# The feed-forward products with the weights held in the array: gate and up written with the hidden features on the partitions, in tiles of 512-wide and 256-wide products

## The chip, the core and the metric

The program runs on one core of a Trainium2 chip. The metric is the device time of one execution in microseconds (us); the kernel before takes 1625.7 us, the median of three runs.

## What is computed

Two blocks of two layers each work on one sequence of 256 tokens with 1024 features. The first block (two hybrid layers) isn't touched. In the second block each layer has two feed-forward parts, so there are four of them in the program (named f10, f20, f11, f21 in the code), and each computes

```python
def swiglu(h, w_gate, w_up, w_down):
    return (jax.nn.silu(h @ w_gate) * (h @ w_up)) @ w_down
...
x = x + 0.5 * swiglu(rms_norm(x, norm), w_gate, w_up, w_down)
```

with `h` 256 x 1024, `w_gate` and `w_up` 1024 x 2816 and `w_down` 2816 x 1024, all in float32.

## The kernel before

**Products.** Every float32 product is made of three products of a shorter format (fp32r): each operand is split into a high part and a rest, and high x high, high x rest and rest x high are summed in PSUM. ACT copies a weight block from its landing place in `ring` to `weights_high` and so rounds it (`split_until` of the ACT program); DVE subtracts that from the block and leaves the rest in place (`split_until` of the DVE program, L2036). The normalized, transposed activations stand as `xT_high` (`xh`) and `xT_rest` (`xl`), eight slices of 128 features x 256 tokens each.

**A feed-forward part** goes over its 2816 hidden features in 11 pairs of 256 (`PAIRS`, index `j`). The PE program `st_ffn` makes, for each pair:
- the gate and up products (`gate_up`), in two steps `z` of four slices each, since a weight block (4 slices of 256 gate and 256 up columns) is one landing. For each half `t` of the tokens a 128 x 128 piece of `xT` is loaded into the array and 512 weight columns are streamed past it, so a bank holds 128 tokens x (256 gate, 256 up). That is 48 products of 512 columns for a pair;
- between the two steps, four transposes of the pair before (`hidden_transposes`, L1250), which bring its hidden values from token rows to feature rows;
- the down products of the pair before (`down`): 24 products of 512 columns into four accumulators in banks 4 to 7.

The first pair of f10, f20 and f21 does its two token halves one after the other, with transposes of the norm between them. The last down products (pairs 9 and 10) stand behind the loop, with the transposes of pair 10 between them.

**What hangs on it.** ACT takes Silu of the gate half of a bank (`st_ffn`), DVE multiplies it by the up half (L2524), PE transposes, ACT rounds the transposed values to `hidden_high` (`hidden_high`), DVE makes `hidden_rest` (L2541). The queues of ACT and DVE are in the order of the text: in `st_ffn` of pair `j` the splits of the blocks g(j,1) and d(j-1), the high part and the rest of the hidden values of pair `j-1`, the split of g(j+1,0), then Silu and product of pair `j`. `weights_high` holds three blocks (`HIGHS`), so a split waits until PE has used the block three places earlier.

**Banks.** `group` gives a result the bank that was handed out longest ago, among banks 0 to 3 while the accumulators are open, and makes PE wait until its last reader is done (`frees=`). In f10 the norm of the memory tokens is worked in between: after pairs 5 to 8 PE makes four transposes (`norm_part`, L859) into one bank of the four.

Of the kernel before, what the change touches and what calls it, by code (L numbers as in the profile page):

```python
# [16 lines left out]
F32 = mybir.dt.float32  # L17
F32R = mybir.dt.float32r
U32 = mybir.dt.uint32
ALU = mybir.AluOpType  # L20
ACT = mybir.ActivationFunctionType
AX = mybir.AxisListType.X

P = 128
S = 256
NT = S // P
D = 1024
KD = D // P
# [324 lines left out]
def two_blocks(nc, w, out, old):  # L353
# [46 lines left out]
    with ctx:  # L400
# [7 lines left out]
        def at(key):  # L408

            return old.at[key] if old.at else ("counting", 1)  # L410

        def sb(name, shape, dtype=F32):
            return ctx.enter_context(nc.sbuf_tensor(name, shape, dtype))
# [9 lines left out]
        rest = sb("weights_rest", [P, RING, SLOT], F32R)  # L423
        small = sb("small", [P, 512])
        ARENA = 28464
        xh, xl = (sb(n, [P, KD, S], F32R) for n in ("xT_high", "xT_rest"))
        wh = sb("weights_high", [P, HIGHS, SLOT], F32R)
        over_raw = ExitStack()
        arena = over_raw.enter_context(nc.sbuf_tensor("arena", [P, ARENA], F32))
# [20 lines left out]
        top = [0]  # L450

        def view(*dims, at=None, parts=False):
            n = int(np.prod(dims))
            if at is None:
                at = top[0]
                top[0] += n
                assert top[0] <= ARENA, top[0]
            v = (arena_parts if parts else arena)[:, at:at + n]
            names = "abcd"[:len(dims)]
            if len(dims) > 1:  # L460
                v = v.rearrange(f"p ({' '.join(names)}) -> p {' '.join(names)}", **dict(zip(names[1:], dims[1:])))
            return v
# [55 lines left out]
        xs2 = view(NT, D)  # L518
        pb2 = view(2, 2, 2, S, at=0)
        pt2 = view(2, 2, 2, P)  # L520
        sq2 = view(2, 2, S)
        rn2 = view(2, 2, S)
        sg = view(2, 2, S)
# [236 lines left out]
        def _(eng):  # L760
# [7 lines left out]
            def group(key, among=None):  # L768

                among = [i for i in among or range(4 if acc_open[0] else 8) if i not in kept]  # L770
                b = min(among, key=lambda i: age[i])
                age[b] = clock[0]
                clock[0] += 1
                if use[b] is not None:
                    for read in old.freed.get(use[b], []):
                        pe.wait_ge(*read)
                    assert not old.at or use[b] in old.freed, use[b]
                use[b] = key
                new.bank[key] = b
                return PB[b]  # L780
# [445 lines left out]
            def gate_up(st, j, z, t, b, order):  # L1226
# [13 lines left out]
                if z or t:  # L1240
                    ins.then_inc(*pe.mark(*marks, **dict(used=key) if t else {}))

            def hidden_transposes(st, j):

                id = st[1]
                b = group((id, "hT", j))
                for t in range(NT):
                    pe.wait_ge(*at((id, "h32", j, t)))
                    for d in range(2):
                        ins = eng.transpose(b[:, d * S + t * P:d * S + t * P + P], sg[:, j % 2, t, d * P:d * P + P], ident)  # L1250
                ins.then_inc(*pe.mark((id, "hT", j)))

            def open_acc(st):
                for j in range(4):
                    group(("acc", st[1], j), among=[4 + j])
                acc_open[0] = True
# [35 lines left out]
            def st_ffn(st):  # L1292
                id, pairs = st[1], PAIRS
                _, _, begin, end = st
                st = ffn_of(st)
                if id in BY_TOKENS.values():
                    fresh[0] = None
                else:
                    need_xT(id)
                acc_open[0] = True  # L1300
                order = list(enumerate(SLICES))
                for j in range(begin, end):
                    b = [group((id, "gu", j, t)) for t in range(NT)]
                    if j == 0 and id in BY_TOKENS.values():
                        for z in range(2):
                            gate_up(st, j, z, 0, b[0], order[4 * z:4 * z + 4])
                        transposes(id, 1)
                        for z in range(2):
                            gate_up(st, j, z, 1, b[1], order[4 * z:4 * z + 4])
                    else:  # L1310
                        for z in range(2):
                            for t in range(NT):
                                gate_up(st, j, z, t, b[t], order[4 * z:4 * z + 4])
                            if j and z == 0:
                                hidden_transposes(st, j - 1)
                    if j == 1:
                        open_acc(st)
                    if j and j < pairs - 1:
                        down(st, j - 1, (0, 1), (0, 1), used=True)
                if end == pairs:  # L1320
                    down(st, pairs - 2, (0,), (0, 1))
                    hidden_transposes(st, pairs - 1)
                    down(st, pairs - 2, (1,), (0,))
                    down(st, pairs - 1, (0,), (0, 1))
                    down(st, pairs - 2, (1,), (1,), used=True)
                    down(st, pairs - 1, (1,), (0, 1), used=True)
                    acc_open[0] = False
                    if id in BY_TOKENS:
                        transposes(BY_TOKENS[id], 0)
# [142 lines left out]
        def _(eng):  # L1472
# [157 lines left out]
            def copy(dst, group, src, *keys, func=ACT.Copy, chain=False, **kw_):  # L1630
                ac.wait_ge(*at(group))
                A(dst, src, func, **kw_).then_inc(*ac.mark(*keys, frees=group))
                if chain:
                    ac.wait_ge(*ac.last())
# [224 lines left out]
            def st_ffn(st):  # L1859
                id = st[1]  # L1860
                _, _, begin, end = st
                st = ffn_of(st)
                for j in range(begin, end):
                    split_until(split_no[(st, "g", j, 0)] + 3)
                    if j:
                        hidden_high(st, j - 1)
                        split_until(split_no[(st, "g", j, 0)] + 4)
                    for t in range(NT):
                        g = (id, "gu", j, t)
                        copy(sg[:, j % 2, t, :], g, ps(g, 2, S)[:, 0, :], (id, "s", j, t), func=ACT.Silu)  # L1870
                if end == PAIRS:
                    n = split_no[(st, "d", PAIRS - 1)] + 1
                    split_until(n)
                    hidden_high(st, PAIRS - 1)
                    if id not in BY_TOKENS:
                        split_until(n + 2)

            def hidden_high(st, j):

                id = st[1]  # L1880
                if j >= 2:
                    ac.wait_ge(*at(("used", (st, "d", j - 2))))
                copy(hh[:, j % 2], (id, "hT", j), ps((id, "hT", j), 2, S), (id, "hh", j))

            def st_memke(st):
# [133 lines left out]
        def _(eng):  # L2019
# [491 lines left out]
            def st_ffn(st):  # L2511
                id = st[1]
                _, _, begin, end = st
                st = ffn_of(st)
                for j in range(begin, end):
                    split_until(split_no[(st, "g", j, 0)] + 3)
                    if j:
                        hidden_rest(id, j - 1)
                        split_until(split_no[(st, "g", j, 0)] + 4)
                    for t in range(NT):  # L2520
                        g = (id, "gu", j, t)
                        dv.wait_ge(*at((id, "s", j, t)))
                        h = sg[:, j % 2, t, :]
                        TTs(h, ps(g, 2, S)[:, 1, :], h, ALU.mult).then_inc(*dv.mark((id, "h32", j, t), frees=g))  # L2524
                if end == PAIRS:
                    n = split_no[(st, "d", PAIRS - 1)] + 1
                    split_until(n)
                    hidden_rest(id, PAIRS - 1)
                    if id in BY_TOKENS:
                        add_and_norm(st, BY_TOKENS[id])  # L2530
                        return
                    split_until(n + 1)
                    add_acc(st, 0.5)
                    if n < len(split):
                        split_until(n + 1, more=1)

            def hidden_rest(id, j):

                dv.wait_ge(*at((id, "hh", j)))
                g = (id, "hT", j)  # L2540
                TTs(hl[:, j % 2], ps(g, 2, S), hh[:, j % 2].bitcast(F32), ALU.subtract).then_inc(*dv.mark((id, "h", j), frees=g))  # L2541

# [250 lines left out]
```

## Time and profile before

| | |
|---|---|
| runs | 1625.54, 1625.7, 1626.99 us |
| the profiled execution: its time | 1628.02 us |
| the profiled execution: its span | 1626.2 us |
| mean granted clock of TensorE | 0.987 of 2.4 GHz |
| PE busy | 1568.9 us, 96% |
| PE weight loads busy (they overlap products) | 1356.9 us, 83% |
| DVE busy | 1031.5 us, 63% |
| ACT busy | 885.5 us, 54% |
| HBM read | 249.90 MB, 154 GB/s over the span |

The span runs from the first to the last instruction of the profiled execution; its time holds the start and end as well. PE is the engine of the products, PEld its weight loads, DVE VectorE, ACT ScalarE. The durations of products in the trace are modelled and overlap one another, so the cost of a product is read from the distance between the starts of two neighbours, not from its duration. In the trace's names `bank<-A,B` the operand that is streamed stands first and the one that is held in the array second.

### The profile page before, as it was taken

The page shows a single profiled execution, that of the slowest core. Times are in us where ns is not written, and L with a number is a line of the kernel's source. Part 1 is how long each engine was busy: PE and PEld are TensorE (multiplying, and loading weights), DVE is VectorE, ACT ScalarE, POOL GpSimd, SP SyncE. Part 2 cuts the span into 40 slices and gives each one's busy share as a digit, 9 for nine tenths or more (in the row PEclk, how much of TensorE's full clock was granted, in tenths as well). Part 3 has the DMA queues.
Part 4 walks back from the last instruction along what each step waited for, and adds up shares of the span by engine and source line. Part 5 has one row for each costly group of instructions (what it writes and reads, how often), then busy time and mean ns, then how long its engine had stood idle before and what let it go on. Part 6 is the DMA issues. An engine that isn't in the chain of part 4 may idle for free.

```text
span 1626.2 us, 24593 instructions
## 1 busy us (share of the span) xinstructions
PE 1568.9 (96%) x10174; PEld 1356.9 (83%) x10174; DVE 1031.5 (63%) x1599; ACT 885.5 (54%) x1413; POOL 67.4 (4%) x58
## 2 busy tenths in 40 slices
PE   7999999999999999999989999989999999899999
PEld 7999877989877788889987888878888888678887
DVE  6987675798764745555776655456555556764554
ACT  5886564696564645446446544445454446654442
POOL 0113000013100000000000000000000000000000
PEclk9999999999999999999999999999999999999999
DMA  7535224534324665555424565544655553256562
GB/s 233 182 97 168 82 91 150 181 119 136 94 76 143 202 212 181 182 179 181 132 79 130 181 192 190 188 131 152 211 182 182 188 173 112 71 171 192 181 186 99
DMA packets 203615, 252.55 MB, mean 155 GB/s; under 512 B 17136, under 2 KB 183280, under 8 KB 203376
## 3 DMA queue, kind: packets, MB, share of 16 engines
q1 hardware_dynamic: 203504, 250.97, 48.2%
q8 instruction: 81, 1.33, 0.3%
q14 instruction: 30, 0.25, 0.0%
HBM read 249.90 MB, written 1.05 MB: 154 GB/s over the span
## 4 chain that ended last, share of the span: by engine, by line
PE 86%; DVE 7%; ACT 4%; DMA 1%; issue 1%; SPq 0%; POOL 0%; DVEq 0%; POOLq 0%; ACTq 0%
PE bank L802 83%; ACT arena L1487 2%; DVE weights_rest L2036 2%; PE bank L1250 1%; DMA ring<-in_w_in 1%; ACT weights_high L1487 1%; PE bank L1184 1%; DVE xT_rest L2430 1%; DVE small L2358 0%; PE bank L859 0%; DVE arena L2184 0%; DVE x L2399 0%; DVE weights_rest_more L2036 0%; PE bank L839 0%; ACT L1482 0%
## 5 line engine op out<-in xcount | busy, mean ns | idle before, releaser
L2036 DVE TENSOR_TENSOR weights_rest<-ring,weights_high 128x1024 fp32r<-128x1024 f32 (+2 forms) x410 | 481.7, 1218 | 174.5 <-ACT weights_high L1487 172.8
L1487 ACT ACTIVATE weights_high<-ring 128x1024 fp32r<-128x1024 f32 (+2 forms) x410 | 398.6, 1025 | 133.5 <-PE bank L802 116.9
L802 PE MATMUL bank<-weights_high,xT_high 128*128 128x512 f32 (+1 forms) x864 | 330.6, 387 | 8.8 <-DVE xT_rest L2430 3.5
L802 PE MATMUL bank<-weights_high,xT_rest 128*128 128x512 f32 (+1 forms) x800 | 301.5, 377 | 0.0
L1487 ACT ACTIVATE arena<-bank 128x512 f32<-128x512 f32 (+5 forms) x316 | 143.1, 471 | 263.5 <-PE bank L802 252.2
L802 PE MATMUL bank<-xT_high,weights_high 128*128 128x256 f32 (+1 forms) x936 | 274.4, 293 | 5.6 <-DVE weights_rest L2036 2.9
L802 PE MATMUL bank<-xT_rest,weights_high 128*128 128x256 f32 (+1 forms) x936 | 267.5, 286 | 0.0
L802 PE MATMUL bank<-xT_high,weights_rest 128*128 128x256 f32 (+1 forms) x904 | 258.2, 286 | 0.0
L802 PE MATMUL bank<-weights_rest,xT_high 128*128 128x512 f32 (+1 forms) x680 | 256.4, 381 | 0.0
L802 PEld LDWEIGHTS bank<-weights_high,xT_high 128*128 128x128 f32 x864 | 162.6, 189 | 42.1 <-issue 5.0
L802 PEld LDWEIGHTS bank<-xT_high,weights_high 128*128 128x128 f32 (+1 forms) x936 | 180.6, 193 | 12.0 <-issue 6.0
L802 PEld LDWEIGHTS bank<-xT_rest,weights_high 128*128 128x128 f32 (+1 forms) x936 | 180.7, 193 | 1.7 <-issue 1.4
L802 PEld LDWEIGHTS bank<-xT_high,weights_rest 128*128 128x128 f32 (+1 forms) x904 | 174.3, 193 | 0.2
L802 PEld LDWEIGHTS bank<-weights_high,xT_rest 128*128 128x128 f32 x800 | 150.8, 189 | 26.5 <-issue 0.5
L802 PEld LDWEIGHTS bank<-weights_rest,xT_high 128*128 128x128 f32 x680 | 128.1, 188 | 24.9
L802 PE MATMUL bank<-arena 128*64 128x64 f32 (+5 forms) x2040 | 141.7, 258 | 7.5 <-ACT arena L1487 6.2
L802 PEld LDWEIGHTS bank<-arena 128*64 128x64 f32 (+2 forms) x2040 | 119.3, 156 | 28.3 <-issue 12.0
L802 PE MATMUL bank<-weights_high,arena_parts 128*128 128x512 f32 (+1 forms) x416 | 115.8, 382 | 2.3 <-DVE small L2363 2.3
L1487 ACT ACTIVATE hidden_high<-bank 128x512 fp32r<-128x512 f32 x44 | 26.3, 598 | 154.8 <-PE bank L1250 154.8
L2541 DVE TENSOR_TENSOR hidden_rest<-bank,hidden_high 128x512 fp32r<-128x512 f32 x44 | 30.4, 692 | 116.8 <-ACT hidden_high L1487 116.8
L2036 DVE TENSOR_TENSOR weights_rest_more<-ring_more,weights_high 128x1024 fp32r<-128x1024 f32 x68 | 81.0, 1231 | 33.7 <-ACT weights_high L1487 33.4
L802 PE MATMUL bank<-weights_high,hidden_high 128*128 128x512 f32 x352 | 100.1, 391 | 0.1
(187 smaller groups left out, 1944.9 us busy)
## 6 DMA issues: line engine op xcount, KB each, us to landing
ring<-in_w_in SPq DMA_DIRECT2D x36, 1024.0 KB, 5.2
ring<-in_ffn_w_gate SPq DMA_DIRECT2D x71, 512.0 KB, 4.0
ring<-in_ffn_w_up SPq DMA_DIRECT2D x71, 512.0 KB, 5.0
ring<-in_ffn_w_down SPq DMA_DIRECT2D x34, 1024.0 KB, 4.9
ring<-in_w_out SPq DMA_DIRECT2D x22, 1024.0 KB, 4.9
ring<-in_w_in_a SPq DMA_DIRECT2D x11, 1024.0 KB, 5.3
ring_more<-in_ffn_w_down SPq DMA_DIRECT2D x10, 1024.0 KB, 4.9
ring_more<-in_ffn_w_gate SPq DMA_DIRECT2D x17, 512.0 KB, 4.0
```

The lines of the kernel that those rows point to most:

```text
L802: return eng.matmul(o, a, b, start=first, stop=last)
L1184: ins = eng.transpose(b[:, c:c + P], pb[:, t, f, kt * P:kt * P + P], ident)
L1250: ins = eng.transpose(b[:, d * S + t * P:d * S + t * P + P], sg[:, j % 2, t, d * P:d * P + P], ident)
L1487: return eng.activation(dst, src, func, **kw_)
L2036: TTs(rest_slot(b)[:, part], raw_slot(b)[:, part], high_slot(key)[:, part].bitcast(F32), ALU.subtract).then_inc(*dv.mark(("rest", key, z)))
L2430: STT(out=xl[:, k, to], in0=src, scalar=g, in1=xh[:, k, to].bitcast(F32), op0=ALU.mult, op1=ALU.subtract).then_inc(*dv.mark(("xl", id, t, ...
L2541: TTs(hl[:, j % 2], ps(g, 2, S), hh[:, j % 2].bitcast(F32), ALU.subtract).then_inc(*dv.mark((id, "h", j), frees=g))
```

## The change

For all pairs but the first of each part, `gate_up_tiles` takes the place of `gate_up`. A 128 x 128 piece of the weights (input features x hidden features) is held in the array, and the tokens are streamed past it. `xT_high` and `xT_rest` become the two halves of one tensor `xT`, so that the high weights meet both parts of a slice in one product of 512 columns; the rest of the weights meets the high part alone, in a product of 256 columns. A pair has four tiles (gate and up for each half `f` of the 256 hidden features), each with its own bank, which holds 128 hidden features x (256 tokens of the products with x's high part, 256 of those with its rest). In step 0 each tile has four products of 512 columns and then four of 256; in step 1 four of 256 and then four of 512. DVE adds the two halves of a bank with a `tensor_reduce` over pairs (`both_halves`), for four tiles a pair; ACT takes Silu of the gate sum in place, DVE multiplies by the up sum. The values have the features on the partitions already, so pairs 1 to 10 have no transposes; `hidden_high` and `hidden_rest` read SBUF instead of a bank. The transposes of pair 0 stay, between the steps of pair 1.

```diff
@@ -423,7 +423,8 @@
-        xh, xl = (sb(n, [P, KD, S], F32R) for n in ("xT_high", "xT_rest"))
+        xT = sb("xT", [P, KD, 2, S], F32R)
+        xh, xl = xT[:, :, 0], xT[:, :, 1]
@@ -518,6 +519,7 @@
+        up = view(2, S, at=top[0])
@@ -1240,10 +1242,35 @@
+            def gate_up_tiles(st, j, z, banks, order):
+
+                id, key = st[1], (st, "g", j, z)
+                wv = landed(key)
+                for i in range(4):
+                    f, c = divmod(i, 2)
+                    if z == 0:
+                        banks.append(group((id, "tile", j, i)))
+                    b = banks[i]
+                    cols = slice(256 * c + P * f, 256 * c + P * f + P)
+                    both = b.rearrange("p (a b) -> p a b", a=2)
+                    widths = ("rest", "both") if z else ("both", "rest")
+                    for width in widths:
+                        for n, k in order:
+                            if k % 4 >= 2:
+                                second_half(key)
+                            if width == "both":
+                                ins = mm(both, wv[0][:, k % 4, cols], xT[:, k, :, :], n == 0, n == KD - 1)
+                            else:
+                                ins = mm(b[:, 0:S], wv[1][:, k % 4, cols], xh[:, k, :], False, False)
+                    if z:
+                        ins.then_inc(*pe.mark((id, "tile", j, i), **dict(used=key) if i == 3 else {}))
+                if not z:
+                    ins.then_inc(*pe.mark(used=key))
...
-                b = group((id, "hT", j))
+                b = group((id, "hT", j), among=range(4, 8))
@@ -1300,8 +1327,19 @@
                 for j in range(begin, end):
+                    if j:
+                        banks = []
+                        gate_up_tiles(st, j, 0, banks, order[0:4])
+                        if j == 1:
+                            hidden_transposes(st, 0)
+                        gate_up_tiles(st, j, 1, banks, order[4:8])
+                        if j == 1:
+                            open_acc(st)
+                        if j < pairs - 1:
+                            down(st, j - 1, (0, 1), (0, 1), used=True)
+                        continue
...
                     down(st, pairs - 2, (0,), (0, 1))
-                    hidden_transposes(st, pairs - 1)
                     down(st, pairs - 2, (1,), (0,))
@@ -1866,6 +1897,10 @@
+                        if j:
+                            ac.wait_ge(*at((id, "gate", j, t)))
+                            A(sg[:, j % 2, t, :], sg[:, j % 2, t, :], ACT.Silu).then_inc(*ac.mark((id, "s", j, t)))
+                            continue
@@ -1880,6 +1915,10 @@
+                if j:
+                    ac.wait_ge(*at((id, "h32", j, 1)))
+                    A(hh[:, j % 2], sg[:, j % 2], ACT.Copy).then_inc(*ac.mark((id, "hh", j)))
+                    return
@@ -2534,9 +2576,33 @@
+            def hidden_tiles(id, j):
+
+                def both_halves(dst, i, *keys):
+                    g = (id, "tile", j, i)
+                    v = ps(g, 2, S)
+                    dv.wait_ge(*at(g))
+                    eng.tensor_reduce(dst, v.rearrange("p a b -> p b a"), AX, ALU.add).then_inc(*dv.mark(*keys, frees=g))
+
+                def product(f):
+                    dv.wait_ge(*dv.last())
+                    dv.wait_ge(*at((id, "s", j, f)))
+                    h = sg[:, j % 2, f, :]
+                    TTs(h, up[:, f, :], h, ALU.mult).then_inc(*dv.mark((id, "h32", j, f)))
+
+                both_halves(sg[:, j % 2, 0, :], 0, (id, "gate", j, 0))
+                both_halves(up[:, 0, :], 1)
+                both_halves(sg[:, j % 2, 1, :], 2, (id, "gate", j, 1))
+                product(0)
+                both_halves(up[:, 1, :], 3)
+                product(1)
```

PE's order in one pair in the middle of f10. Before, the rows around the transposes between the two steps (`bank3` is the second token half, `bank1` the transposes, `bank2` the first token half again):

```order
L802 MATMUL bank3<-weights_high,xT_high 128x512
L802 MATMUL bank3<-weights_high,xT_rest 128x512
L802 MATMUL bank3<-weights_rest,xT_high 128x512
L1250 MATMUL bank1<-const,arena2 128x128 x4
L802 MATMUL bank2<-weights_high,xT_high 128x512
L802 MATMUL bank2<-weights_high,xT_rest 128x512
L802 MATMUL bank2<-weights_rest_more,xT_high 128x512
```

With the change, the end of step 0, step 1 and the first down products of such a pair (four banks, one for each tile):

```order
L804 MATMUL bank3<-xT,weights_high 128x512 x4
L804 MATMUL bank3<-xT,weights_rest 128x256 x4
L804 MATMUL bank1<-xT,weights_rest_more 128x256 x4
L804 MATMUL bank1<-xT,weights_high 128x512 x4
L804 MATMUL bank0<-xT,weights_rest_more 128x256 x4
L804 MATMUL bank0<-xT,weights_high 128x512 x4
L804 MATMUL bank2<-xT,weights_rest_more 128x256 x4
L804 MATMUL bank2<-xT,weights_high 128x512 x4
L804 MATMUL bank3<-xT,weights_rest_more 128x256 x4
L804 MATMUL bank3<-xT,weights_high 128x512 x4
L804 MATMUL bank4<-weights_high,hidden_high 128x512
```

The transposes are gone from between the steps, the streamed operand is now `xT`, and the products change their width 14 times in a pair.

DVE's order in a pair of f10, before (the splits of two blocks, the hidden rest of the pair before, the split of the next pair's first block, the two products of the pair):

```order
L2036 TENSOR_TENSOR weights_rest<-ring,weights_high 128x1024 x4
L2541 TENSOR_TENSOR hidden_rest<-bank,hidden_high 128x512
L2036 TENSOR_TENSOR weights_rest_more<-ring_more,weights_high 128x1024 x2
L2524 TENSOR_TENSOR arena<-bank,arena 128x256 x2
L2104 TENSOR_SCALAR arena<-arena,small 128x1024 x2
```

and with the change:

```order
L2075 TENSOR_TENSOR weights_rest<-ring,weights_high 128x1024 x4
L2604 TENSOR_TENSOR hidden_rest<-arena,hidden_high 128x512
L2075 TENSOR_TENSOR weights_rest_more<-ring_more,weights_high 128x1024 x2
L2585 TENSOR_REDUCE arena<-bank 128x256 x3
L2591 TENSOR_TENSOR arena<-arena 128x256
L2585 TENSOR_REDUCE arena<-bank 128x256
L2591 TENSOR_TENSOR arena<-arena 128x256
L2143 TENSOR_SCALAR arena<-arena,small 128x1024 x2
```

Four reductions are added for each pair, behind the split of the next pair's first block and ahead of everything of the next pair.

## Rows read from the trace of the kernel before

**Rows 1.** The page: engines' busy time, and the chain that ended last by engine.
```profile
PE 1568.9 (96%) x10174; PEld 1356.9 (83%) x10174; DVE 1031.5 (63%) x1599; ACT 885.5 (54%) x1413; POOL 67.4 (4%) x58
...
PE 86%; DVE 7%; ACT 4%; DMA 1%; issue 1%; SPq 0%; POOL 0%; DVEq 0%; POOLq 0%; ACTq 0%
```
**Rows 2.** The chain in order of time, in f20: start, duration (us), what.
```profile
906.20 16.36 PE bank L802 x72
922.56 0.44 PE bank L1250 x4
923.00 16.37 PE bank L802 x72
```
**Rows 3.** PE's timeline, one pair of f10: start, duration (us), line, instruction.
```profile
604.10 0.39 PE L802 MATMUL bank<-weights_high,xT_high 128*128 128x512 f32 x1
...
609.32 0.39 PE L802 MATMUL bank<-weights_rest,xT_high 128*128 128x512 f32 x1
609.55 0.60 PE L1250 MATMUL bank<-const,arena 128*128 128x128 f32 x4
609.90 0.48 PE L802 MATMUL bank<-weights_high,xT_high 128*128 128x512 f32 x1
610.22 0.40 PE L802 MATMUL bank<-weights_high,xT_rest 128*128 128x512 f32 x1
...
615.48 1.07 PE L802 MATMUL bank<-weights_high,hidden_high 128*128 128x512 f32 x4
```
**Rows 4.** PE's timeline, projections of the first block: a run of 95 products, weights held.
```profile
338.74 0.28 PE L802 MATMUL bank<-xT_rest,weights_high 128*128 128x256 f32 x1
...
350.02 0.28 PE L802 MATMUL bank<-xT_high,weights_rest 128*128 128x256 f32 x1
```
**Rows 5.** PE's timeline, end of f10: last 512-wide products, then 256-wide ones.
```profile
729.46 0.39 PE L802 MATMUL bank<-weights_high,hidden_rest 128*128 128x512 f32 x1
729.69 0.39 PE L802 MATMUL bank<-weights_rest,hidden_high 128*128 128x512 f32 x1
729.92 0.28 PE L802 MATMUL bank<-arena_parts,weights_high 128*128 128x256 f32 x1
...
730.15 0.28 PE L802 MATMUL bank<-arena_parts,weights_rest 128*128 128x256 f32 x1
```
**Rows 6.** PE's timeline, last down products of f10 with pair 10's transposes.
```profile
718.23 0.62 PE L802 MATMUL bank<-weights_high,hidden_high 128*128 128x512 f32 x2
...
720.95 0.60 PE L1250 MATMUL bank<-const,arena 128*128 128x128 f32 x4
...
722.96 0.50 PE L802 MATMUL bank<-weights_high,hidden_high 128*128 128x512 f32 x1
...
725.84 0.61 PE L802 MATMUL bank<-weights_high,hidden_high 128*128 128x512 f32 x2
```
**Rows 7.** DVE's timeline, one pair of f20; in brackets idle time and its end.
```profile
929.89 2.36 DVE L2036 TENSOR_TENSOR weights_rest<-ring,weights_high 128x1024 fp32r<-128x1024 f32 x2 [0.52 <-ACT weights_high L1487]
935.06 2.36 DVE L2036 TENSOR_TENSOR weights_rest<-ring,weights_high 128x1024 fp32r<-128x1024 f32 x2 [2.81 <-ACT weights_high L1487]
940.48 0.69 DVE L2541 TENSOR_TENSOR hidden_rest<-bank,hidden_high 128x512 fp32r<-128x512 f32 x1 [3.06 <-ACT hidden_high L1487]
941.42 2.36 DVE L2036 TENSOR_TENSOR weights_rest<-ring,weights_high 128x1024 fp32r<-128x1024 f32 x2 [0.26 <-ACT weights_high L1487]
```
**Rows 8.** Groups by form: busy us, mean ns of one, idle before and its end.
```profile
L2524 DVE TENSOR_TENSOR arena<-bank,arena 128x256 f32<-128x256 f32 x88 | 37.0, 421 | 71.3 <-ACT arena L1487 71.3
L2541 DVE TENSOR_TENSOR hidden_rest<-bank,hidden_high 128x512 fp32r<-128x512 f32 x44 | 30.4, 692 | 116.8 <-ACT hidden_high L1487 116.8
L2358 DVE TENSOR_REDUCE small<-bank 128x1 f32<-128x256 f32 x28 | 10.6, 419 | 1.9 <-PE bank L802 1.4
```
**Rows 9.** Stretches: length, busy us (and instructions) of PE, PEld, DVE, ACT, POOL; clock.
```profile
927.50:944.30 16.80, 16.80 (x78) 13.91 (x77) 8.53 (x9) 7.17 (x9) 0.00 (x0) 1.00 0.58 188
```
**Rows 10.** PE's and DVE's timelines around the first memory-norm transposes in f10.
```profile
637.72 0.60 PE L859 MATMUL bank<-const,arena 128*128 128x128 f32 x4
638.07 0.48 PE L802 MATMUL bank<-weights_high,xT_high 128*128 128x512 f32 x1
...
641.28 0.87 DVE L2125 TENSOR_SCALAR arena_parts<-bank,vec 128x256 fp32r<-128x256 f32 x2
642.25 0.88 DVE L2130 SCALAR_TENSOR_TENSOR arena_parts<-bank,vec,arena_parts 128x256 fp32r<-128x256 f32 x2
```

More of the change, by code:

```diff
@@ L1302, in st_ffn @@
                 for j in range(begin, end):
+                    if j:
[9 more added lines that the diff above has]
+                        continue
                     b = [group((id, "gu", j, t)) for t in range(NT)]
-                    if j == 0 and id in BY_TOKENS.values():
+                    if id in BY_TOKENS.values():
                         for z in range(2):
@@ L1313, in st_ffn @@
                                 gate_up(st, j, z, t, b[t], order[4 * z:4 * z + 4])
[L1314 to L1319, printed above, removed]
                 if end == pairs:
                     down(st, pairs - 2, (0,), (0, 1))
-                    hidden_transposes(st, pairs - 1)
                     down(st, pairs - 2, (1,), (0,))
@@ L2519, in st_ffn @@
                         split_until(split_no[(st, "g", j, 0)] + 4)
+                    if j:
+                        hidden_tiles(id, j)
+                        continue
                     for t in range(NT):
@@ L2535, in st_ffn @@
                         split_until(n + 1, more=1)
+            def hidden_tiles(id, j):
[15 more added lines that the diff above has]
+                product(1)
             def hidden_rest(id, j):
                 dv.wait_ge(*at((id, "hh", j)))
+                if j:
+                    TTs(hl[:, j % 2], sg[:, j % 2], hh[:, j % 2].bitcast(F32), ALU.subtract).then_inc(*dv.mark((id, "h", j)))
+                    return
                 g = (id, "hT", j)
```

## The prediction

> **What bounds the kernel now.** I read the engines' shares first, then the chain of work, then PE's timeline of the stage that the change touches, and last the other engines there. PE is busy for 96% of the span and holds 86% of the chain [rows 1]. In the feed-forward parts it is more than that: in a stretch of one pair PE is busy for all 16.80 us at a granted clock of 1.00, DVE for 8.53 and ACT for 7.17 [rows 9]. The chain in order of time shows the period there: 72 products, 0.44 us for the four transposes, 72 products again, 923.00 - 906.20 = 16.80 us [rows 2]. Nothing else is on the chain. So in this stage the time is the sum of what PE is given to do, and a shorter list of PE work is worth its length as long as DVE and ACT keep up.
>
> **PE's prices.** All from distances between starts.
> - A wide product (512 columns): 24 of them from 604.10 to 609.55, so 5.45 / 24 = 0.227 us each [rows 3]. This is with the weights streamed and the tokens held.
> - A narrow product (256 columns): 94 distances from 338.74 to 350.02, 0.120 us each [rows 4]. These hold the weights and stream xT, as the changed kernel does. Two narrow ones are thus 0.240, or 0.013 more than a wide one.
> - The four transposes between the steps: 609.55 to the first down product at 615.48 is 5.93 us for the transposes and 24 wide products; less 5.45 it leaves 0.48 us [rows 3]. Of this 0.35 is the transposes themselves (609.55 to 609.90), 0.09 the first product behind them (0.32 to the next instead of 0.227), and the rest is spread over the next few.
>
> **The change, part by part.**
> 1. *Gate and up.* A pair goes from 48 wide products to 32 wide and 32 narrow. The columns are the same, 24,576. Before 48 x 0.227 = 10.90 us; after 32 x 0.227 + 32 x 0.120 = 11.11. That is 0.21 us more a pair, for 10 pairs in each of 4 parts: +8.3 us. A wide product with the weights held doesn't occur in the trace. From below it could be two narrow ones without any cost for the 16 more products (then this term is 0); from above it could meet a price for the change of width (a rival below). I take the 0.227, since the narrow products have the same extra 0.013 us over their bare columns at 2.4 GHz (256 columns are 0.107 us, 512 are 0.213) whichever side is streamed.
> 2. *Transposes inside the loop.* Pairs 1 to 10 of each part had them; pair 1 keeps those of pair 0. 9 x 0.48 = 4.3 us a part, 17.3 us in all less.
> 3. *Transposes at the end.* From 720.95 to 725.84 the tail of f10 takes 4.89 us for pair 10's transposes, 18 wide products and a short wait for the hidden rest; 18 x 0.227 is 4.09, so 0.80 us goes [rows 6], 3.2 us in four parts. What replaces the wait: after the last tile DVE has a reduction and a product, ACT the rounding, DVE the subtraction, about 0.7 + 0.4 + 0.6 + 0.7 us and the handovers, some 3 us, and DVE comes to it up to 1 us late. The 18 down products of pair 9 cover 4.09 us. I count no wait.
> 4. *DVE.* Four reductions a pair are new. The nearest rows are the reduction of 256 values out of a bank, 419 ns, and the subtraction that reads 512 out of a bank, 692 ns [rows 8]; a bank's 512 values should cost like the second, 0.69 us. The lower bound is the 0.42, the upper the 1.18 us of a piece of 1024 (2.36 / 2) [rows 7]. DVE then has 8.5 + 4 x 0.69 = 11.3 us in a pair of 16.5, at the upper bound 13.3. The order matters more than the sum: the reductions stand behind the split of the next pair's first block. That split begins when step 0 ends and ends some 3.6 us later; the reductions and products then run until about 2 us after step 1, against 1 us now. The next split on DVE is wanted 11 us after step 1, and the four banks are wanted again only after the down products, 5.45 us. Nothing waits, so this costs nothing. Without that cover (if a reduction took over 2.0 us, (16.5 - 8.5) / 4) DVE would set the pair's time.
> 5. *ACT.* Silu and the rounding read SBUF instead of banks, same counts and sizes, with 7.2 us busy of 16.8 [rows 9]. Nothing. The waits move from PE to DVE, and ACT's queue behind them (the split of the next block) has the room shown in 4.
> 6. *Banks.* A pair now takes four banks where it took two, so nothing of the four is left over. In pairs 6 to 9 of f10 the fourth tile gets the bank of the memory norm's transposes. After the first of these, PE starts products at 638.07 and would reach the fourth tile after 3 x 1.39 us and the 0.1 of the first load, at 642.3; DVE is done with that bank at 642.25 + 0.88 = 643.1 [rows 10]. That is 0.8 us of wait. After the other three DVE has no scaling to do (0.87 + 0.1 less) and is just done in time. In each part's pair 1 the third and fourth tile need the banks of pair 0, which DVE's products release about 1 us after pair 0 ends; the third tile starts after 2.8. Nothing.
> 7. *DMA, splits.* Blocks are used up in the same order and at nearly the same distance; 16.5 us instead of 16.8 for three blocks raises the rate by 2%. Nothing.
>
> Sum: +8.3 - 17.3 - 3.2 + 0.8 = -11.4 us. A pair's period goes from 16.80 to 16.80 - 0.48 + 0.21 = 16.53 us. The profiled execution's span of 1626.2 would be 1614.8, its own time of 1628.02 would be 1616.6; the median of the runs lies 2.3 us below that execution's time, and from it 1625.7 the forecast is **1614.3 us**, 0.7% less.
>
> **Rivals.**
> *Slower: a wide product behind narrow ones shows its weight load.* Mechanism: the weights of the next product are loaded while the running one streams. A narrow product gives half the time for that. The price where a load is not hidden is in the trace: 0.09 us for the first wide product behind the transposes [rows 3]. A pair has 7 changes from narrow to wide; 7 x 40 x 0.09 = 25 us, so 1639.5 us. It decides from 11.4 / 280 = 0.04 us a change. For it: no row shows this change in fp32r. Against it: in a run of narrow products each load hides behind a narrow product already [rows 4], and the change from wide to narrow, 729.69 to 729.92, takes the usual 0.23 [rows 5]. Chance 7%.
> *No load is hidden in a full array.* If a load could not run beside a product, each of the 16 more products a pair would bring a load of 0.09: 640 x 0.09 = 58 us instead of 8.3, so 1664 us. Rows 4 speak against it: 0.120 us for 256 columns leaves 0.013 beside the 0.107 of the columns. Chance 1%. The Trainium skill, "TensorE: Matmul & The Clock Gate", Part 3, states such a rule (loads overlap running products only when their row groups differ), and these products use all rows; the trace disagrees with its number of 0.013 us.
> *The reductions make DVE the bound.* At 2.5 us each a pair would take 18.5 us instead of 16.5, 40 x 2 = 80 us more, 1694 us. The rows of 0.42 and 0.69 us are far from it [rows 8]; what is unknown is the pattern, two values 1 KB apart. Chance 2%. The Trainium skill, "VectorE: DVE Perf Modes", calls this reduction the slowest DVE operation and advises against it on the hot path; the 8 us of free DVE time a pair [rows 9] are why I don't follow it here.
> *The gain is eaten in small coins.* Each of the 14 changes of width costs another 0.013 us, as each product does: 560 x 0.013 = 7.3 us, 1621.6; with 0.02 it is 1625.5, no change. Nothing in rows 5 shows it, and their resolution of 0.01 us doesn't exclude it. Chance 8%.
> *The 16 more products cost nothing*, because the 0.013 us come from changing what is held and streamed by another rule than I think: 1606 us, 2%.
>
> **How the numbers follow.** The forecast has 80%, the rivals 7, 1, 2, 8 and 2%. The likeliest case by itself spans 1610 to 1619 (single terms off by a few hundredths of a microsecond in 40 pairs). The range goes from 1608 to 1623: it takes in most of the small coins and part of the way to 1606, and leaves out the rivals that are slower. A difference of 0.2%, 3.3 us, is about what a measurement of this kernel can tell from none. Faster by more (under 1622.4): the forecast, the 1606 case and a part of the small coins, 85%. Within: 6%. Slower: 9%.
>
> **What would show it.** A pair's period in the chain is 16.53 us with no transposes in it; starts of wide products in a tile 0.227 us apart, of narrow ones 0.120, and the first of a new width like its neighbours. If the first wide one behind narrow ones stands 0.3 us before its next, the first rival is right. A reduction takes 0.69 us, and DVE is busy for about 11.3 us in a pair. PE waits 0.8 us for DVE once in f10 and not at the end of a part. If gaps of PE appear in the middle of pairs, my cover in 4 or 6 is wrong.

## The result: 0.3% faster, less than half of the forecast

The changed kernel takes 1621.53 us (median of nine runs, 1618.89 to 1624.74) against 1626.23 us for the kernel before in the same runs; the ratio is 0.9968 with a 95% interval of 0.996 to 0.9976. That is 4.7 us less. The forecast was 11.4 us less, 1614.3 us in a range from 1608 to 1623: the time lies inside the range, but the gain is 0.41 of what was forecast. One of the ten executions of the kernel g8 below took 7950.06 us and is left out of its ratio.

The profiled execution took 1624.74 us, the slowest of the nine, so the readings below are distances inside the feed-forward parts, not against the span. The page's busy times of the changed kernel:

```profile
PE 1563.7 (96%) x10654; PEld 1374.6 (85%) x10654; DVE 1126.3 (69%) x1759; ACT 890.7 (55%) x1413; POOL 67.4 (4%) x58
```

PE has 480 products more (640 new, 160 transposes gone) and DVE 95 us more than in [rows 1]. PE's timeline over one pair of f20 (start, duration, instruction; neighbours of one kind are merged):

```profile
945.33 1.09 PE L804 MATMUL bank<-weights_high,hidden_high 128*128 128x512 f32 x4
946.26 1.07 PE L804 MATMUL bank<-weights_high,hidden_rest 128*128 128x512 f32 x4
...
950.80 1.07 PE L804 MATMUL bank<-xT,weights_high 128*128 128x512 f32 x4
951.71 0.64 PE L804 MATMUL bank<-xT,weights_rest 128*128 128x256 f32 x4
952.18 1.09 PE L804 MATMUL bank<-xT,weights_high 128*128 128x512 f32 x4
953.11 0.63 PE L804 MATMUL bank<-xT,weights_rest 128*128 128x256 f32 x4
...
961.07 1.09 PE L804 MATMUL bank<-xT,weights_high 128*128 128x512 f32 x4
961.99 0.39 PE L804 MATMUL bank<-weights_high,hidden_high 128*128 128x512 f32 x1
```

The pair's period is 961.99 - 945.33 = 16.66 us. It was 16.80 [rows 2] and was forecast at 16.53. There is no gap in it and nobody is waited for; the products themselves are slower than priced. The first four wide products, behind the long run of down products, take 951.71 - 950.80 = 0.91 us, as priced (4 x 0.227). Four wide ones behind narrow ones take 953.11 - 952.18 = 0.93, and so do the first four down products behind the tile (945.33 to 946.26), though these stream weights as they always did.

DVE in the same stretch (in brackets its idle time and what ended it), and its reductions as a group:

```profile
952.09 2.36 DVE L2075 TENSOR_TENSOR weights_rest<-ring,weights_high 128x1024 fp32r<-128x1024 f32 x2 [3.10 <-ACT weights_high L1518]
954.37 0.69 DVE L2604 TENSOR_TENSOR hidden_rest<-arena,hidden_high 128x512 fp32r<-128x512 f32 x1
957.68 2.36 DVE L2075 TENSOR_TENSOR weights_rest<-ring,weights_high 128x1024 fp32r<-128x1024 f32 x2 [2.62 <-ACT weights_high L1518]
959.96 1.88 DVE L2585 TENSOR_REDUCE arena<-bank 128x256 f32<-128x512 f32 x3
```
```profile
L2585 DVE TENSOR_REDUCE arena<-bank 128x256 f32<-128x512 f32 x160 | 102.5, 682 | 0.0
```

A reduction takes 682 ns (0.69 us was taken). DVE still stands idle for 2.6 and 3.1 us in a pair until ACT has rounded a weight block; in return ACT's two Silu now wait 2.1 and 0.8 us for DVE's reductions, which PE doesn't feel. The one place in these parts where PE waits for DVE and did not before is behind the memory norm, here in f10:

```profile
633.21 1.09 PE L804 MATMUL bank<-weights_high,hidden_high 128*128 128x512 f32 x4
...
644.25 0.94 PE L804 MATMUL bank<-xT,weights_high 128*128 128x512 f32 x3 [0.76 <-DVE arena_parts L2169]
...
651.34 0.86 PE L804 MATMUL bank<-weights_high,hidden_high 128*128 128x512 f32 x3
...
668.47 0.85 PE L804 MATMUL bank<-weights_high,hidden_high 128*128 128x512 f32 x3
```
and in f11:

```profile
1228.24 1.17 PE L804 MATMUL bank<-xT,weights_high 128*128 128x512 f32 x4 [0.77 <-DVE arena_parts L2169]
```

The fourth tile waits 0.76 us for the bank of the norm's transposes, and that pair takes 651.34 - 633.21 = 18.13 us; the next, with transposes and without the wait, 17.13. So one wait costs 1.0 us, and there are two of them: f11, in the second layer, has a memory norm in it as well.

### The profile page after: what moved, and what is told of

The parts are those of the page before. It is cut to its first block, busy times and chain, and to the rows that moved or that the text cites. A ratio compares the mean times of both kernels' runs of the same rounds, so it can differ in the third digit from the quotient of the medians.

```text
span 1623.0 us, 25818 instructions
## 1 busy us (share of the span) xinstructions
PE 1563.7 (96%) x10654; PEld 1374.6 (85%) x10654; DVE 1126.3 (69%) x1759; ACT 890.7 (55%) x1413; POOL 67.4 (4%) x58
## 4 chain that ended last, share of the span: by engine, by line
PE 82%; DVE 9%; ACT 6%; DMA 1%; issue 1%; SPq 0%; POOL 0%; DVEq 0%; ACTq 0%; POOLq 0%
PE bank L804 80%; ACT arena L1518 3%; DVE weights_rest L2075 2%; ACT weights_high L1518 1%; DMA ring<-in_w_in 1%; DVE arena L2223 1%; PE bank L1186 1%; DVE xT L2469 1%; DVE weights_rest_more L2075 1%; DVE small L2397 0%; ACT L1513 0%; PE bank L861 0%; DVE x L2438 0%; DVE arena L2717 0%; SPq L736 0%
## 5 line engine op out<-in xcount | busy, mean ns | idle before, releaser
L804 PE MATMUL bank<-xT,weights_high 128*128 128x256 f32 (+2 forms) x3152 | 699.5, 332 | 7.8 <-DVE weights_rest L2075 3.9
L804 PEld LDWEIGHTS bank<-xT,weights_high 128*128 128x128 f32 (+1 forms) x3152 | 515.0, 191 | 48.0 <-issue 7.1
L804 PE MATMUL bank<-xT,weights_rest 128*128 128x256 f32 (+1 forms) x1928 | 417.3, 283 | 0.0
L804 PEld LDWEIGHTS bank<-xT,weights_rest 128*128 128x128 f32 (+1 forms) x1928 | 327.1, 190 | 19.2
L1518 ACT ACTIVATE arena<-bank 128x512 f32<-128x512 f32 (+6 forms) x236 | 112.5, 501 | 161.3 <-PE bank L804 150.1
L804 PE MATMUL bank<-weights_high,xT 128*128 128x256 f32 (+1 forms) x384 | 98.9, 346 | 7.8 <-DVE xT L2469 3.6
L2585 DVE TENSOR_REDUCE arena<-bank 128x256 f32<-128x512 f32 x160 | 102.5, 682 | 0.0
L804 PE MATMUL bank<-weights_high,hidden_rest 128*128 128x512 f32 x352 | 99.4, 389 | 0.0
L804 PEld LDWEIGHTS bank<-weights_high,arena_parts 128*128 128x128 f32 x416 | 76.5, 192 | 16.6 <-DVE small L2402 2.5
L804 PE MATMUL bank<-weights_rest,hidden_high 128*128 128x512 f32 x272 | 75.6, 389 | 0.0
```

Source lines behind the costliest of these rows:

```text
L804: return eng.matmul(o, a, b, start=first, stop=last)
L1518: return eng.activation(dst, src, func, **kw_)
L2585: eng.tensor_reduce(dst, v.rearrange("p a b -> p b a"), AX, ALU.add).then_inc(*dv.mark(*keys, frees=g))
```

## The experiments

The question was where 6.7 us of the forecast went. What a pair takes beyond the forecast 16.53 us is called its surcharge below. Three theories for the slow wide products: wide products behind other ones settle only after some ten products (**settling**); each change from narrow to wide has a fixed price (**price per change**); a wide product is slower when the weights are held (**held weights**). And two for the cover: DVE is hidden but at the norm, or it is late elsewhere too.

Periods are distances of the first down product of two neighbouring pairs in f20, read from each run's timeline.

| kernel | starts, us | period | median, us | ratio to before (95%) |
|---|---|---|---|---|
| changed kernel | 945.33, 961.99 | 16.66 | 1621.53 | 0.9968 (0.996 to 0.9976) |
| g8: 8 of a width | 940.45, 957.04 | 16.59 | 1622.58 | 0.9981 (0.9967 to 0.9995) |
| g16: 16 of a width | 948.43, 964.98 | 16.55 | 1629.94 | 1.0019 (1.0008 to 1.0031) |
| alt: width alternates | 940.79, 957.54 | 16.75 | 1622.8 | 0.9979 (0.9968 to 0.999) |
| wide_only | 947.71, 960.40 | 12.69 | 1479.17 | one run |
| rest384 | 946.52, 964.96 | 18.44 | 1691.44 | one run |
| rest512 | 943.43, 963.38 | 19.95 | 1750.85 | one run |
| red2: reductions twice | 942.87, 959.52 | 16.65 | 1627.64 | one run |
| early | 939.05, 955.71 | 16.66 | 1617.41 | 0.995 (0.9937 to 0.9963) |
| g16_early | 940.09, 956.64 | 16.55 | 1614.51 | 0.9929 (0.9916 to 0.9942) |

### Longer groups: g8 and g16

(Cut to the loops; the body is the same, and `GROUP` is 4 in g16.)

```diff
+                GROUP = 2
-                for i in range(4):
...
+                for i0 in range(0, 4, GROUP):
                     for width in widths:
+                        for i in range(i0, i0 + GROUP):
                             for n, k in order:
```

> Same products and counts as the changed kernel, but widths grouped over two tiles (8 wide, 8 narrow): 3 changes from narrow to wide in a pair instead of 7. Settling (the first 10 or so wide products behind narrow ones take up to 0.234 us, whatever the number of changes): a group of 8 pays about 0.034 us, the last with the down products 0.04, so a pair of 16.62 us against 16.66. Price per change (0.018 us each): 3 x 0.018, 16.59 us. Held weights make every wide product 0.232: unchanged, 16.66.

> All 16 wide products of a step together, then all 16 narrow ones (step 1 the other way round): 1 change from narrow to wide in a pair. Settling: about 0.04 us once, a pair of 16.56 to 16.58 us, 3 to 4 us less in 40 pairs, less 2 to 3 us lost in f10 and f11, where the fourth bank is now wanted 1.4 us earlier behind the memory norm's transposes. Price per change: 16.55 us. Held weights make every wide product slow: 16.66 as before. By position the wide products of step 1 should read 0.234, 0.232, 0.232, then reach 0.227 by the eleventh.

The periods are 16.59 and 16.55 us. The surcharge is thus 0.13 us in the changed kernel, 0.06 in g8 and 0.02 in g16, for 7, 3 and 1 changes from narrow to wide: held weights, which foresaw 16.66 for all three, are out. The price per change met both periods, at 0.02 us each; settling missed them by 0.01 to 0.03 us, as it foresaw 16.62 and 16.56 to 16.58. g16's timeline:

```profile
953.87 3.79 PE L804 MATMUL bank<-xT,weights_high 128*128 128x512 f32 x16
957.50 2.08 PE L804 MATMUL bank<-xT,weights_rest 128*128 128x256 f32 x16
959.41 2.08 PE L804 MATMUL bank<-xT,weights_rest_more 128*128 128x256 f32 x16
961.33 3.82 PE L804 MATMUL bank<-xT,weights_high 128*128 128x512 f32 x16
964.98 1.07 PE L804 MATMUL bank<-weights_high,hidden_high 128*128 128x512 f32 x4
```

Sixteen wide products behind down products take 3.63 us, sixteen behind narrow ones 3.65. Product by product, the starts in this last group are 234, 236, 228, 232 and 231 ns apart, and 227 or 226 from the sixth on: the surcharge of 0.02 us is paid in the first five, and a group of 16 pays as much as a group of 4.

As whole kernels neither beats the changed one, and g16 is slower than the kernel before. The reason is the other term, larger here than expected (2 to 3 us): with the wide products together, the fourth bank is wanted earlier, and in g16 PE waits 2.19 us for the memory norm's bank in the first pair behind the norm, then 1.23 in the following ones:

```profile
640.51 1.84 PE L804 MATMUL bank<-xT,weights_high 128*128 128x512 f32 x4 [2.19 <-DVE arena_parts L2171]
...
660.55 1.17 PE L804 MATMUL bank<-xT,weights_high 128*128 128x512 f32 x4 [1.23 <-DVE arena_parts L2171]
```

All four pairs behind the norm are longer, in f10 and in f11. Against the same pairs without a wait (17.03 to 17.05 us in g16_early below) g16 loses 15.2 us in these eight; in g8 waits of 0.25 to 1.23 us cost 6.0 us in all. In f10's first pair it is not the wait alone. Behind it the granted clock fell, as g16's stretches show (length, busy us of PE, PEld, DVE, ACT, POOL, then the clock):

```profile
640.00:645.00 5.00, 4.49 (x21) 4.14 (x22) 0.96 (x2) 0.00 (x0) 0.00 (x0) 0.66 0.00 0
1229.00:1234.00 5.00, 4.95 (x37) 4.81 (x38) 1.25 (x2) 1.84 (x2) 0.00 (x0) 1.00 0.13 30
```

In the first stretch wide products are up to 0.427 us apart and narrow ones 0.213, the lower of the two clock levels (1.2 GHz), and that pair takes 21.02 us. In f11 PE waited as long, 2.21 us, the clock stayed at 1.00, and the pair takes 19.49.

### The most changes: alt

```diff
-                    for width in widths:
-                        for n, k in order:
+                    for n, k in order:
+                        for width in widths:
```

> Widths alternate product by product: 32 changes from narrow to wide in a pair. Settling: every wide product at 0.232 to 0.235 us and every narrow one at 0.113 to 0.118 (the first narrow one behind a wide one takes 0.113 to 0.118 in the changed kernel), so 16.6 to 16.75 us a pair, near the changed kernel. Price of 0.018 us per change: 25 more changes, 0.45 us more a pair, about 17.1 us, 18 us more in all.

```profile
946.59 0.40 PE L804 MATMUL bank<-xT,weights_high 128*128 128x512 f32 x1
946.82 0.28 PE L804 MATMUL bank<-xT,weights_rest 128*128 128x256 f32 x1
946.94 0.40 PE L804 MATMUL bank<-xT,weights_high 128*128 128x512 f32 x1
947.18 0.28 PE L804 MATMUL bank<-xT,weights_rest 128*128 128x256 f32 x1
947.30 0.40 PE L804 MATMUL bank<-xT,weights_high 128*128 128x512 f32 x1
```

With 31 changes from narrow to wide (the 32 above is one too many) a pair takes 16.75 us, at the edge of what settling gave and far from the 17.1 of a price of 0.018 per change. A wide product stands 0.23 to 0.24 us before the next, a narrow one 0.11 to 0.12. The surcharge is 16.75 - 16.53 = 0.22 us, 0.007 for each change: about 0.02 for a whole group behind a change, a third of that where the group is a single product. So it is not a price paid once at each change: the first few products of a group pay it, as in g16, and a group of one pays only a part.

### One width alone: wide_only, rest512, rest384

```diff
-                            else:
-                                ins = mm(b[:, 0:S], wv[1][:, k % 4, cols], xh[:, k, :], False, False)
```

(This is wide_only, which leaves out the products of the weights' rest, so its gate and up lack that part. rest384 and rest512 keep the product, with 384 or 512 columns of `xT` instead of 256 of `xh`.)

> The products of the weights' rest with x's high part are left out in pairs 1 to 10 (so gate and up lack that part); 32 wide products with the weights held remain and no narrow ones. Held weights make a wide product slow: distances of 0.232 us in a tile. Settling or price per change: 0.227 us throughout, wherever PE doesn't wait for splits.

> The same with 512 columns (the weights' rest meets both parts of x): 64 products of one width. If the width is what matters, 64 x 0.227 + 5.44 = 19.95 us a pair and no slow products. If it is the tile, its bank or the change from the high weights to the rest, 0.13 us more, 20.08, with 0.234 at each change.

> The 32 narrow products of a pair are 384 columns wide instead of 256 (the weights' rest also meets half of x's rest, so a small term more is summed). Settled prices: 0.227 and 384 / 2.4 + 13 ns = 0.173 us, so 32 x 0.227 + 32 x 0.173 + 5.44 = 18.24 us a pair. If any change of width unsettles the wide products: 18.24 + 0.13 = 18.37 us, first wide ones behind a change at 0.234. If it takes a product as short as 256 columns, under which the next load just finishes: 18.24 us, all wide ones at 0.227.

wide_only's 32 wide products in a pair:

```profile
953.15 7.42 PE L804 MATMUL bank<-xT,weights_high 128*128 128x512 f32 x32
960.40 0.84 PE L804 MATMUL bank<-weights_high,hidden_high 128*128 128x512 f32 x3
```

They take 960.40 - 953.15 = 7.25 us, 0.2266 each, with the weights held and with the same tiles and banks; its pair of 12.69 us and 32 narrow ones at 0.120 give back the 16.53. rest512 has the tiles, the banks and the step from high weights to the rest, but no change of width, and its pair takes 19.95 us, as was foreseen for a kernel without a surcharge. So neither the held weights nor the tile nor the operand is the cause. rest384 brings the changes back, with products that are longer than the narrow ones:

```profile
952.89 0.87 PE L804 MATMUL bank<-xT,weights_rest 128*128 128x384 f32 x4
953.60 1.09 PE L804 MATMUL bank<-xT,weights_high 128*128 128x512 f32 x4
954.52 0.88 PE L804 MATMUL bank<-xT,weights_rest 128*128 128x384 f32 x4
955.24 1.08 PE L804 MATMUL bank<-xT,weights_high 128*128 128x512 f32 x4
```

Its wide groups take 0.92 us as well, and some of its groups of 384 columns 0.71 or 0.72 instead of 4 x 0.173 = 0.69: 18.44 us a pair, 0.20 over the 18.24 of the settled prices (those of a long run of equal products). A change of width unsettles the products behind it, and not only a product of 256 columns. Both values that were on record, 18.24 and 18.37, were too low, since the shorter ones settle too.

### Is DVE covered: red2

```diff
+                    eng.tensor_reduce(dst, v.rearrange("p a b -> p b a"), AX, ALU.add).then_inc(*dv.mark())
+                    dv.wait_ge(*dv.last())
                     eng.tensor_reduce(dst, v.rearrange("p a b -> p b a"), AX, ALU.add).then_inc(*dv.mark(*keys, frees=g))
```

> Each of DVE's reductions is done twice into the same place (same result), 2.7 us more DVE work in a pair, 14 us of 16.66. If DVE is covered, pairs stay at 16.66 us. If DVE's lateness already holds PE back somewhere in a pair, periods grow by up to 2.7 us.

In the middle of a part nothing changes, 16.65 us. At the ends it does: PE waits before pair 10's down products, in each of the four parts, and the wait behind the norm grows from 0.76 to 1.62 us.

```profile
719.77 0.61 PE L804 MATMUL bank<-weights_rest,hidden_high 128*128 128x512 f32 x2
721.92 0.47 PE L804 MATMUL bank<-weights_high,hidden_high 128*128 128x512 f32 x1 [1.53 <-DVE hidden_rest L2606]
```

So both theories of the cover have a place: DVE's reductions are hidden in the pairs, as forecast, and the cover at the end of a part, where the changed kernel waits for nothing, is less than 2.7 us deep.

### The norm's bank: early, and both together: g16_early

```diff
-                    split_until((pieces[0] + 1) // 2 + 2)
+                    split_until(n_part - 1)
...
+                if st[0] == "norm_part":
+                    split_until(n_part)
```

(with `n_part` the old goal, and the same in ACT's program)

> The changed kernel, but ACT and DVE read the memory norm's transposes out of their bank ahead of the second weight split, not behind it. If that bank is what the fourth tile waits for, the first pair behind the norm goes from 18.13 to 17.14 us in f10 and in f11 and the others stay at 17.14: 2 us less in all. If the wait is for something else (the split, the hidden rest), 18.1 stays or another wait takes its place.

> All 16 wide products of a step together, with the memory norm's bank read early. If the 18.5 and 19.5 to 21.0 us pairs of the version with 16 together came from that bank, all pairs behind the norm fall to about 17.03 (16.55 and 0.48 for the transposes) and the rest stay at 16.55: 40 x 0.11 and 2 x 1 us less than the changed kernel, about 6.5 us, so some 11 us less than the kernel before, 0.993 of it. If that bank is not the cause, it stays slower than the kernel before.

With the bank read ahead of the second split, no wait is left behind the norm, in either of the two parts: the first pair behind it takes 17.13 us in both, and the others stay, which is the 2 us that was foreseen. The kernel takes 1617.41 us; beside the changed kernel that is more than 2 us, but the intervals of the two ratios overlap. With 16 products of a width as well it takes 1614.51 us, 0.7% less than the kernel before. Its timeline of the pair that took 18.13 us:

```profile
629.84 1.07 PE L804 MATMUL bank<-weights_high,hidden_high 128*128 128x512 f32 x4
...
635.28 0.60 PE L861 MATMUL bank<-const,arena 128*128 128x128 f32 x4
635.64 3.92 PE L804 MATMUL bank<-xT,weights_high 128*128 128x512 f32 x16
639.40 4.00 PE L804 MATMUL bank<-xT,weights_rest 128*128 128x256 f32 x32
643.23 3.82 PE L804 MATMUL bank<-xT,weights_high 128*128 128x512 f32 x16
646.88 1.07 PE L804 MATMUL bank<-weights_high,hidden_high 128*128 128x512 f32 x4
```

646.88 - 629.84 is 17.04 us, 16.55 and the transposes, with no wait. This kernel is rid of the wait and of nearly all of the surcharge. The forecast's sum without the wait and with 0.02 us a pair is -11.4 - 0.8 + 40 x 0.02 = -11.4 us; measured is 11.6 us less than the kernel before. So the two terms together account for what was missing.

## Why the prediction went wrong, by its steps

**Step 1, gate and up, is the term that was mis-sized.** It priced all 32 wide products at the 0.227 us of a long run of equal products and found +0.21 us a pair; measured is 16.66 - 16.80 + 0.48 = +0.34. The missing 0.13 us is the surcharge of wide products behind narrow ones, 40 x 0.13 = 5.2 us. The row that showed it stood in the text: behind the transposes the wide products of [rows 3] are slow too, beyond the first one (the 23 from 610.22 to 615.48 take 5.26 us, 0.05 more than at 0.2266 each), and I booked that to the transposes ("the rest is spread over the next few") without asking what else would set it off. I looked for an exposed weight load, 0.09 us, not for a few nanoseconds over several products. The rival of the small coins, at 8%, priced 560 changes at 0.013, 7.3 us, and gave 1621.6 us. It was right that the changes of width cost something, and 5.2 us came of it; but they don't cost a fixed price each, as alt shows, and that its total meets the measured time is luck, since 1.2 us of the shortfall are the bank of step 6. The likeliest case spanned 1610 to 1619 us; the time lies in the stated range because its upper end was set to take in most of this rival.

**Step 2, the transposes, was right**: in the changed kernel a pair with the norm's four transposes and no wait takes 17.13 us, 0.47 more than one without; 0.48 was taken. **Step 3 as well**: from the first of the last down products to the next stage's first product it was 729.92 - 718.23 = 11.69 us in f10 [rows 5, 6] and is now 10.91, 0.78 less against a forecast of 0.80:

```profile
719.41 0.63 PE L804 MATMUL bank<-weights_high,hidden_high 128*128 128x512 f32 x2
```
```profile
730.32 0.40 PE L804 MATMUL bank<-arena_parts,weights_high 128*128 128x256 f32 x2
```

**Steps 4, 5 and 7** (DVE, ACT, DMA cost nothing) held in the changed kernel; red2 shows how far the first reaches. DVE is busy for 10.9 us in the pair (11.3 was forecast):

```profile
945.30:962.00 16.70, 16.70 (x90) 14.31 (x89) 10.91 (x14) 7.33 (x10) 0.00 (x0) 1.00 0.57 189
```

The advice of the Trainium skill, "VectorE: DVE Perf Modes", Rules for kernel authors, to consider restructuring a `tensor_reduce` on a hot path had no weight here: 682 ns each, and twice as many leave the pairs' period as it is.

**Step 6, the banks, found the right wait and counted half of it**: 0.8 us once in f10, where the trace has 1.0 us in f10 and again in f11. The schedule has a memory norm in both layers; I read one.

The sum with the measured sizes: -11.4 + 5.2 + (2.0 - 0.8) = -5.0 us, beside 4.7 measured.

**The slower rivals** didn't come. A wide product behind a narrow one takes 0.23 to 0.24 us, not 0.32. The rule that loads overlap running products only with other row groups (the Trainium skill, "TensorE: Matmul & The Clock Gate", Part 3) doesn't hold for these either: narrow products that fill the array follow each other at 0.12 us in g16 too (957.50 to 959.41, 16 of them), where a load of 0.09 us beside the 0.107 of the columns would make it 0.20.

What stays open is why a change of width unsettles the products behind it. That it is the change of width, and not the held operand, the tile, the bank or the weights' part, is shown by wide_only, rest512 and rest384, and that the order alone sets its size by g8, g16 and alt, which have the same products; what in the engine takes several products to settle, no run here shows.

## What to carry to other kernels

A price read from a long run of equal products holds in a long run of equal products; before it is used in a mixed order, read what the same product costs in the first five places behind something else, and multiply by how often the order is broken. Group by width as far as banks allow, and look who holds the bank that the longer group wants sooner. When a stage is found to wait for something, count the places in the program where the stage occurs before pricing it.

## What the runs showed of the hardware

- In fp32r a product of 512 columns follows its like at 0.227 us and one of 256 at 0.120 (granted clock 1.00), with a weight load for each; the 512 with the weights held (wide_only) as with the activations held [rows 3].
- Behind a change of width the next wide products take longer, together about 0.02 us in a group of 4 or of 16, and 0.007 us where each group is a single product. The same shows behind transposes [rows 3].
- Behind a wait of PE of 2.19 us the granted clock fell in f10 of g16 (0.66 over the next 5 us, narrow products 0.213 us apart) and cost that pair some 1.5 us; behind one of 2.21 us in f11 it stayed at 1.00.
- A reduction of pairs 1 KB apart out of a bank takes 682 ns for 512 values, as much as a subtraction that reads 512 values out of a bank [rows 8].
